# The sum of the rotary turn moves from VectorE to GpSimd

## The edit

GpSimd adds the two products of each turn into the destination. VectorE keeps the two multiplications, and the multiplication by the sine now counts up a new semaphore, `rope_sin`, instead of the chain semaphore that VectorE itself waited on. GpSimd waits for `rope_sin` (and from the third turn on for `rope_cos`), and its sum counts up `rope_done`. The eleven sums stand in GpSimd's program between its `inverse_root(5)` and `add_up(1)`.

```diff
--- before.py
+++ after.py
@@ -537,7 +537,7 @@
     act_hi, act_ready = sem("ffn_act_hi"), sem("ffn_act_ready")
     rope_done, wi_T = sem("rope_done"), sem("wi_out")
     fixed_ready = sem("fixed_ready")
-    rope_turned, rope_full, rope_cos = (sem(n) for n in ("rope_turned", "rope_full", "rope_cos"))
+    rope_turned, rope_full, rope_cos, rope_sin = (sem(n) for n in ("rope_turned", "rope_full", "rope_cos", "rope_sin"))
     ix_z, ix_relu, ix_acc = sem("index_z"), sem("index_relu"), sem("index_acc")
     act_chain, dve_chain = sem("act_chain"), sem("dve_chain")
     ones_ready = sem("ones_ready")
@@ -620,6 +620,7 @@
             eng.wait_ge(unit_done, u + 1)
 
     N_ROPE = len(rope_of)
+    roped = {"qi": qi, "kb": kb, "qb": qb, "ka": ka, "qa": qa}
     gain_at, route_gain = (0, 8, 20, 28), 36
     norm_event, post_event, moe_event, last_event = (0, 1, 3, 5), (2, 4), 6, 7
     out0, out20 = first["out"], first["out2"]
@@ -900,6 +901,13 @@
         inverse_root(3)
         inverse_root_by_block(1)
         inverse_root(5)
+        for u, r in rope_of.items():
+            s, n, j = r % 2, T if r == 0 else 2 * T, units[u].get("j", 0)
+            dst = ki[:, :] if r == 0 else roped[units[u]["name"]][:, 2 * j:2 * j + 2, :].rearrange("p a b -> p (a b)")
+            if r >= 2:
+                pool.wait_ge(rope_cos, r - 1)
+            pool.wait_ge(rope_sin, r + 1)
+            nc.gpsimd.tensor_tensor(dst, expo_b[s][:, 0:n], turned_b[s][:, 0:n], ALU.add).then_inc(rope_done, 1)
         add_up(1)
         inverse_root(6)
         for n, tb in enumerate((1, 0)):
@@ -2092,8 +2100,6 @@
             v.tensor_tensor(chunks_of(to_lo, j), in_chunks(2 + j), chunks_of(to_hi, j).bitcast(F32), ALU.subtract)\
                 .then_inc(merged_ready, 1)
 
-        roped = {"qi": qi, "kb": kb, "qb": qb, "ka": ka, "qa": qa}
-
         def take_roped(u):
 
             r, src = rope_of[u], ps[:, bank_of[u], :]
@@ -2108,15 +2114,13 @@
 
         def rope(r, u):
             s, n = r % 2, T if r == 0 else 2 * T
-            name = units[u]["name"]
-            dst = ki[:, :] if r == 0 else flat(roped[name][:, 2 * units[u]["j"]:2 * units[u]["j"] + 2, :])
             if r < 2:
                 dve.wait_ge(rope_full, r + 1)
                 link(v.tensor_tensor(expo_b[s][:, 0:n], expo_b[s][:, 0:n], const("cos")[:, 0:n], ALU.mult))
             else:
                 dve.wait_ge(rope_cos, r - 1)
-            link(v.tensor_tensor(turned_b[s][:, 0:n], turned_b[s][:, 0:n], const("sin")[:, 0:n], ALU.mult))
-            v.tensor_tensor(dst, expo_b[s][:, 0:n], turned_b[s][:, 0:n], ALU.add).then_inc(rope_done, 1)
+            v.tensor_tensor(turned_b[s][:, 0:n], turned_b[s][:, 0:n], const("sin")[:, 0:n], ALU.mult)\
+                .then_inc(rope_sin, 1)
 
         def ffn():
             def gate(i, done):
```

## What the kernel has to compute

```python
def rope(x):
    ...
    cos, sin = jnp.cos(ang), jnp.sin(ang)
    x1, x2 = jnp.split(x.astype(jnp.float32), 2, axis=-1)
    return jnp.concatenate([x1 * cos - x2 * sin, x1 * sin + x2 * cos], axis=-1).astype(x.dtype)
...
    qa = rope(heads(qa, MOBA_HEADS)).transpose(0, 2, 1, 3)
    ka = rope(heads(ka, MOBA_HEADS)).transpose(0, 2, 1, 3)
    ...
    qb = rope(heads(qb, DSA_HEADS)).transpose(0, 2, 1, 3)
    kb = rope(heads(kb, DSA_HEADS)).transpose(0, 2, 1, 3)
    ...
    qi = rope(qi.reshape(b, s, IDX_HEADS, IDX_DIM))
    ki = rope(ki)
```

## Baseline

| what | value |
|---|---|
| median of three runs | 1061.66 us |
| the profiled execution's own time, its span | 1063.41 us, 1061.4 us |
| mean granted clock of TensorE | 0.949 |
| busy: TensorE, VectorE, ScalarE, GpSimd | 922.9, 498.0, 385.3, 28.0 us |
| chain that ended last | TensorE 60%, DMA 31%, VectorE 4% |
| 415 to 440 us: busy TensorE, VectorE, ScalarE | 25.00, 19.03, 17.73 of 25 us |
| 440 to 460 us | 20.00, 17.44, 15.36 of 20 us |
| 460 to 480 us | 20.00, 15.89, 11.98 of 20 us |
| 480 to 500 us | 19.35, 19.34, 12.15 of 20 us |
| 500 to 520 us | 19.73, 18.15, 13.92 of 20 us |
| share of the DMA engines: 535 to 545 us, 575 to 640 us | 0.01, 0.97 to 1.02 |

### Profiler output for the unedited kernel

One profiled execution on the slowest core, in us unless ns is written; L12 is line 12 of the kernel. 1 busy time (PEld: TensorE's weight loads), 2 busy tenths in 40 slices (PEclk: granted clock), 3 DMA queues, 4 the chain that ended last, 5 costly groups with the idle time before them and its releaser, 6 DMA issues.

```text
span 1061.4 us, 22577 instructions
## 1 busy us (share of the span) xinstructions
PE 922.9 (87%) x9950; PEld 762.3 (72%) x9950; DVE 498.0 (47%) x807; ACT 385.3 (36%) x553; POOL 28.0 (3%) x34
## 2 busy tenths in 40 slices
PE   9999999999999999999999997868767566676754
PEld 8998887888888888988777885756545445454643
DVE  5646768687676667889877641101000100010101
ACT  5445766454444347766765340000000000000001
POOL 0200002110000000000000000000000000000000
PEclk9999999999999999999999999989798989887988
DMA  9954434546555655655448999999999999999995
GB/s 328 317 170 162 164 139 163 174 163 198 198 180 176 211 165 160 199 179 179 161 156 312 395 394 429 425 426 421 429 427 429 430 427 429 429 427 431 427 427 208
DMA packets 87135, 309.49 MB, mean 292 GB/s; under 512 B 5652, under 2 KB 46312, under 8 KB 74280
## 3 DMA queue, kind: packets, MB, share of 16 engines
q1 hardware_dynamic: 85536, 304.72, 74.4%
q0 software_dynamic: 912, 3.68, 1.1%
q10 hardware_dynamic: 632, 0.29, 0.1%
HBM read 307.63 MB, written 1.05 MB: 291 GB/s over the span
## 4 chain that ended last, share of the span: by engine, by line
PE 60%; DMA 31%; DVE 4%; issue 2%; ACT 1%; POOL 0%; SPq 0%; DVEq 0%; ACTq 0%
DMA arena<-in_w 30%; PE ps L917 12%; PE ps L919 11%; PE ps L918 11%; PE ps L1027 7%; PE ps L1444 5%; PE ps L1031 4%; PE ps L1470 2%; DMA arena<-in_w_in 1%; PE ps L1209 1%; DVE w_split L1857 1%; PE ps L1423 1%; PE ps L1197 0%; DVE work L2342 0%; PE ps L1361 0%
## 5 line engine op out<-in xcount | busy, mean ns | idle before, releaser
L1857 DVE TENSOR_TENSOR w_split<-arena,w_split 128x2048 fp32r<-128x2048 f32 (+1 forms) x69 | 157.2, 2288 | 30.0 <-ACT w_split L1516 29.5
L1444 PE MATMUL ps<-arena,xg 128*32 128x128 f32 x2688 | 102.4, 313 | 68.0 <-DMA arena<-in_w 65.1
L1516 ACT ACTIVATE w_split<-arena 128x2048 fp32r<-128x2048 f32 x70 | 132.8, 1901 | 63.9 <-PE ps L919 53.0
L2464 DVE TENSOR_TENSOR hid<-silu_e,ps 128x128 f32<-128x128 f32 x32 | 12.1, 378 | 302.1 <-ACT silu_e L1804 302.1
L1444 PEld LDWEIGHTS ps<-arena,xg 128*32 128x32 f32 x2688 | 87.1, 126 | 85.3 <-DMA arena<-in_w 77.8
L917 PE MATMUL ps<-w_split,x_both 128*128 128x512 f32 x256 | 102.1, 399 | 0.9 <-DVE expo_pair L2107 0.7
L919 PE MATMUL ps<-w_split,x_both 128*128 128x512 f32 x256 | 99.8, 390 | 0.0
L918 PE MATMUL ps<-w_split,x_both 128*128 128x512 f32 x256 | 99.8, 390 | 0.0
L1470 PE MATMUL ps<-arena,hid_T 128*32 128x256 f32 x960 | 69.9, 435 | 33.2 <-DMA arena<-in_w 31.4
L1804 ACT ACTIVATE silu_e<-ps 128x128 f32<-128x128 f32 x32 | 8.9, 277 | 229.3 <-PE ps L1444 229.3
L1027 PE MATMUL ps<-x_both,w_split 128*128 128x512 f32 x352 | 83.9, 390 | 0.0
(11 more groups left out here) (329 smaller groups left out, 1503.1 us busy)
## 6 DMA issues: line engine op xcount, KB each, us to landing
arena<-in_w SPq DMA_DIRECT2D x67, 2048.0 KB, 26.0
arena<-in_w_in SPq DMA_DIRECT2D x41, 1024.0 KB, 5.2
even_w<-in_w SPq DMA_DIRECT2D x13, 2048.0 KB, 26.3
arena<-in_w_ffn_in SPq DMA_DIRECT2D x22, 1024.0 KB, 5.1
third_w<-in_w SPq DMA_DIRECT2D x6, 2048.0 KB, 15.6
arena<-in_w_ffn_out SPq DMA_DIRECT2D x11, 1024.0 KB, 4.9
arena<-in_w_out SPq DMA_DIRECT2D x8, 1024.0 KB, 6.4
extra_w<-in_w SPq DMA_DIRECT2D x4, 2048.0 KB, 17.3
```

What stands on the lines that cost most here:

```text
L1444: last = mm(ps[SLOTS * g:SLOTS * g + SLOTS, 6, P * n:P * n + P], xg[:, c, SLOTS * e:SLOTS * e + SLOTS], places[n][:, c, P * g:P * g + P], ...
L1516: fn(w_hi[:, u % 3, 0:n], ring[:, u % 3, 0:n], ACT.Copy).then_inc(hi_ready, 1)
L1857: v.tensor_tensor(w_lo[:, u % 3, 0:n], ring[:, u % 3, 0:n], w_hi[:, u % 3, 0:n].bitcast(F32), ALU.subtract).then_inc(lo_ready, 1)
L2464: v.tensor_tensor(hid[:, :].rearrange("p (b i) -> p i b", b=4), silu_e[:, :].rearrange("p (i b) -> p i b", b=4), ps[:, 6, P:2 * P].rearran ...
```

## Measured

Change in run time: +0.58%.

The changed kernel is slower: a median of 1068.34 us (1066.67 to 1070.31, 6 runs) against 1061.88 us (1060.91 to 1062.55, 6 runs) before; the ratio is 1.0058, with a 95% interval from 1.0047 to 1.0070. The profiled execution took 1067.78 us, with a span of 1065.7 us. The two profiled executions are only 4.4 us apart, the medians 6.5 us. So the place of the loss is read from the traces, its size from the medians.

A forecast was written before the change was run, and what follows sets the result against it. The prediction took TensorE to bound the kernel from 414 to 507 us. Its terms, -0.9 us for two waits and +0.1 us for slips, summed to -0.8 us; it forecast 1060.9 us, between 1059.5 and 1062.4 us.

The forecast's parts named there:

- TensorE bounds this part: From 414 to 507 us TensorE was taken as the limit, busy nearly throughout, losing only 0.65 us between 480 and 500 us.
- what it loses here is still lost at the end: TensorE time won before the experts' weights fill the DMA engines, from about 575 us, should be kept to the end.
- The 7.3 us taken from VectorE: Eleven sums leave VectorE, ten of 0.692 us and one of 0.426 us; nearly all lies beside TensorE's work.
- each sum ends only 0.6 to 0.7 us later, +0.1 us in all: In the turns, sums on GpSimd end about 0.6 to 0.7 us later; +0.1 us for what slips.
- the collision as the way to a slower kernel: GpSimd's sums and VectorE's splits slow each other, sums 1 to 2 us late: about 1064.0 us; slower by over 0.2%: 0.07.
- over 1 us in hand: TensorE's slack at the swapped copies waiting for the sum of `ki`, a wait expected to grow by some 0.3 us.
- half a microsecond: Slack left before the index products at 437.5 us, with the third sum ending near 437.0 instead of 436.3 us.
- Two waits of TensorE on VectorE: Read accumulator near 490 us (0.7 us) and first normalised head near 511 us (0.3 us) should nearly vanish: -0.9 us.

## Afterwards

### Why the prediction was wrong

The prediction was 1060.9 us, no change that matters; measured were 1068.34 us against 1061.88 us, a ratio of 1.0058 (1.0047 to 1.0070).

**The main cause.** Each turn (the rotation of one tensor by cosine and sine) ends in a sum, and GpSimd's first two, those of `ki` and of the first half of `qi`, collide with VectorE's split of a weight unit. VectorE starts the split (128x2048, 2.29 us, two inputs in SBUF) right after the multiplication by the sine, 0.15 to 0.17 us before GpSimd gets to the sum, and GpSimd stands until the split is done: the sums take 2.72 and 3.29 us. With VectorE made to wait for GpSimd's first three sums, and nothing else altered, they took 0.73 and 1.30 us, and the kernel 1062.20 us against 1062.64 us before on that chip (ratio 0.9998). With only those three sums on GpSimd the kernel took 1069.01 us, the whole loss; with only the other eight, 1062.42 us, none of it.

**Where it was right.** TensorE bounds this part, and what it loses here is still lost at the end. An undisturbed sum of 128x512 takes GpSimd about 1.29 us, against 0.692 us on VectorE. The 7.3 us taken from VectorE lay beside TensorE's work and brought next to nothing.

**The step that failed: each sum ends only 0.6 to 0.7 us later, +0.1 us in all.** The price was the median of GpSimd's older sums. Their row had the collision in its maximum of 3.3 us. The timeline of the kernel before shows it from VectorE's side too: the split that ran beside those sums took 3.27 instead of 2.29 us.

```profile
182.12 3.27 DVE L1857 TENSOR_TENSOR w_split<-arena,w_split 128x2048 fp32r<-128x2048 f32 x1 [0.98 <-ACT w_split L1516]
```

The prediction named the collision as the way to a slower kernel, with sums 1 to 2 us late, a total of 1064.0 us and a small chance; the third sum came 5.8 us late. It did not ask what VectorE does next after the sine in each turn. In the timeline of the kernel before, the split followed the sums of `ki` and of both `qi` at once (the third pair at 435.60 and 436.22 us), so taking the sum out puts the split beside it:

```profile
425.73 0.43 DVE L2119 TENSOR_TENSOR ki<-expo_pair,rope_turned 128x256 f32<-128x256 f32 x1
426.07 2.28 DVE L1857 TENSOR_TENSOR w_split<-arena,w_split 128x2048 fp32r<-128x2048 f32 x1
...
430.76 0.69 DVE L2119 TENSOR_TENSOR qi<-expo_pair,rope_turned 128x512 f32<-128x512 f32 x1
431.37 2.29 DVE L1857 TENSOR_TENSOR w_split<-arena,w_split 128x2048 fp32r<-128x2048 f32 x1
```

Sum of `ki`: 0.43 us became 2.72, +2.3 us; first sum of `qi`: 0.69 became 3.29, +2.6 us; third sum +0.6 us.

**The second error in that step: these delays add up.** The turns share two pairs of buffers, so ScalarE's swapped copies of turn r+2 wait for the sum of turn r, and VectorE's cosine and sine for the copies. The sum of `ki` releases the copies of the third turn, these the sum of the second, that the copies of the fourth, and VectorE takes the fourth accumulator before it makes the third's sine. So the third sum ended at 442.1 us instead of 436.3 us, 5.8 us later; 2.3 + 2.6 + 0.6 us and a drift of 0.4 us that the trace has before the first sum come to 5.9 us. The slack before TensorE's index products, which need the third sum, was 1.2 us (436.3 to 437.5 us):

```profile
L1316 PE MATMUL ps<-ki,qi x16: 272/322/373, 437.5 to 457.8; 64*128 64x128 f32 x16
```

They started at 442.1 us, 4.7 us later, 4.3 us without the drift; 3.9 us of it is the wait in front of them. The prediction checked each sum against its own slack alone, "over 1 us in hand" and "half a microsecond".

**What the prediction left out: the clock.** After 3.9 us without a matmul TensorE was granted half its clock, which cost 1.7 us of work in the trace of the changed kernel and 3.1 us in that of the kernel with only the first three sums on GpSimd. With matmuls put in that wait the sums came as late, the clock stayed at 1.00 and the median was 1065.18 us, 3.2 us below the changed kernel. So the loss is 4.3 us of late start and 1.7 to 3.1 us of clock, less half a microsecond that TensorE made up again before the experts' stage (it began that 5.9 us later, drift included): 5.5 to 6.9 us, with 6.5 us measured. The waits that the trace lists behind the index products explain only 0.1 us of this half microsecond; the rest is open.

**The gain that did not come.** Two waits of TensorE on VectorE, 0.7 and 0.3 us, were to vanish, for -0.9 us. The second did. The first shrank to 0.5 us, since VectorE, once shorter, stood 0.57 us waiting for ScalarE's copies ahead of the same instruction, so ScalarE's pace took over. At the end of the kernel even this can't be seen: with only the eight later sums on GpSimd the ratio is 0.9998 (0.9988 to 1.0007).

### What to carry to other kernels

Before an instruction moves from VectorE to GpSimd, look at what VectorE will start in its place. If that is a long instruction with two inputs in SBUF, and it starts first, add nearly its whole duration to the moved one (2.0 us of 2.29 us here); take the collided instances (the maximum of a row) as the price there, not the median. Where turns hand buffers on, follow the delay from turn to turn and compare the sum with the slack. A wait of a busy TensorE can cost clock besides: here 3.9 us of waiting cost another 1.7 to 3.1 us. Filling the wait with matmuls won back the clock alone (1068.3 to 1065.2 us); keeping VectorE off until the short sum was through won back both (1062.2 us).

### What the runs showed of the hardware

The exclusion works both ways and is not a sharing: a split that started first kept its 2.29 us while the sum stood, and a sum that started first made the split take 2.91 us. Short instructions of VectorE with two inputs in SBUF stand as well. Beside the sum at 467.2 us, which kept its 1.29 us, four of the index-score instructions took 2.71 us, where four of them took 1.85 us at 455.5 us; the one that stood took 1.42 us, and none took over 0.49 us before the change:

```profile
466.96 2.71 DVE L2338 SCALAR_TENSOR_TENSOR score<-head_score,index_w,score 128x128 f32<-128x128 f32 x4
```

In the turns near 486 us sums ran beside VectorE's search for the eight largest (one input), and both kept their usual times:

```profile
485.84 1.30 POOL L910 TENSOR_TENSOR ka<-expo_pair,rope_turned 128x512 f32<-128x512 f32 x1 [17.36 <-DVE rope_turned L2122]
```

```profile
486.33 0.43 DVE L2345 MAX8 best<-work 128x8 f32<-128x256 f32 x1
```

A blocked sum shows no gap in the profile: the time that it stands is part of its own duration, 2.72 us for 0.73 us of work. And one and the same wait of 3.9 us was followed by 1.7 us of lost work in one execution and 3.1 us in another. The two kernels do not differ in what runs up to that wait; in the one the clock fell after TensorE had gone on, in the other before.
